# The gate projection of an encoder block: its bias as a one-row product of TensorE, its banks copied out by ScalarE, and PSUM divided four and four

## What was changed

The gate bias is held as two rows of 1024 on partitions 0 and 32, beside a block of ones that is a new input. Each gate piece starts its bank with a product of one row (ones, 1x128, by the bias, 1x512), and the eight products add onto it. TensorE waits for the three small loads before the first piece. VectorE no longer adds the bias; ScalarE copies each bank to `gates`, at given places of its order. The gate banks move from the ring `b_dve` to the ring `turns`; `b_dve` has four banks (five before) and `turns` four (three before).

```diff
--- before.py
+++ after.py
@@ -111,7 +111,7 @@
 
 def encoder_block(nc, x, norm1_g, w_in, sink_logits, pool_w, pool_scale, w_branch, w_gate, b_gate,
                   w_out, norm2_g, w_query_t, sub_keys_t, peer_u_t, peer_v2, peer_uv, norm_final_g,
-                  identity, band, bias_table, iota16, token_ids, out):
+                  identity, band, bias_table, iota16, token_ids, ones, out):
     S, D = x.shape
     TILES = S // P
     KC = D // P
@@ -513,7 +513,8 @@
         hit3 = hit.rearrange("p (n a) -> p n a", a=TOPK)
         hit_by_key = hit.rearrange("p (n a) -> p n a", a=CK)
         hT_now = take(D).rearrange("p (k n) -> p k n", k=KC)
-        gate_bias = take(2 * D)
+        gate_bias = take(D)
+        gate_ones = take(P)
         cell_gate = take(CELLS * CK).rearrange("p (r n) -> p r n", r=CELLS)
 
         region4 = keep("region4", [P, 6656])
@@ -539,7 +540,7 @@
                 if 0 <= t < TILES:
                     if kind in ("key", "gate", "out"):
                         stream_order.append((kind, t, c))
-                    if kind in ("gate", "out", "branch", "logit"):
+                    if kind in ("out", "branch", "logit"):
                         bank_order.append((kind, t, c))
                     else:
                         turn_order.append((kind, t, c))
@@ -619,8 +620,8 @@
         x1_ready, h2_ready = sem("x1_ready"), sem("h2_ready")
         sumsq1_ready, rms1_ready, rstd1_ready = (sem(n) for n in ("sumsq1_ready", "rms1_ready", "rstd1_ready"))
         x1_out, h2_out = sem("x1_stored"), sem("h2_stored")
-        b_dve = Ring(psum[0:5], sem("b_dve_full"), sem("b_dve_free"), 5)
-        turns = Ring(psum[5:8], sem("turns_full"), sem("turns_free"), 3)
+        b_dve = Ring(psum[0:4], sem("b_dve_full"), sem("b_dve_free"), 4)
+        turns = Ring(psum[4:8], sem("turns_full"), sem("turns_free"), 4)
         EXPS = QH + 1
         LOGIT_HEADS = (0, 4, 1, 5, 2, 6, 3, 7)
 
@@ -692,7 +693,7 @@
 
                 def load_hT(t):
                     if t:
-                        b_dve.filled(sp, 0, bank_at["gate", t - 1, 1])
+                        turns.filled(sp, 0, turn_at["gate", t - 1, 1])
                     sp.dma_start(hT_now, hT_d[rows(t), :].rearrange("p (k n) -> p k n", k=KC)).then_inc(hT_in, 16)
 
                 def load_stream(n):
@@ -700,7 +701,7 @@
                         return
                     if n >= SWITCH:
                         kind, t, c = stream_order[n - SWITCH]
-                        if kind == "key":
+                        if kind in ("key", "gate"):
                             turns.filled(sp, 0, turn_at[kind, t, c])
                         else:
                             b_dve.filled(sp, 0, bank_at[kind, t, c])
@@ -752,7 +753,10 @@
                 load_hT(0)
                 for n in range(SWITCH):
                     load_stream(n)
-                sp.dma_start(gate_bias, b_gate.partition_broadcast(P)).then_inc(gate_bias_in, 16)
+                for b in range(2):
+                    sp.dma_start(gate_bias[32 * b:32 * b + 1, :], b_gate[b * D:(b + 1) * D].partition_broadcast(1)
+                                 ).then_inc(gate_bias_in, 16)
+                sp.dma_start(gate_ones[0:64, :], ones).then_inc(gate_bias_in, 16)
                 load_x(0)
                 sp.dma_start(gain[:, :], norm2_g.partition_broadcast(P)).then_inc(gain2_in, 16)
                 sp.dma_start(iota_sb[:, :], iota16).then_inc(iota_in, 16)
@@ -949,12 +953,17 @@
                 def gate(t, c):
                     if c == 2:
                         pe.wait_ge(hT_in, 16 * t + 16)
+                        if t == 0:
+                            pe.wait_ge(gate_bias_in, 48)
                     weights = streamed("gate", t, c).rearrange("p (k n) -> p k n", k=KC)
-                    bank = b_dve.claim(pe, 0, bank_at["gate", t, c])
+                    bank = turns.claim(pe, 0, turn_at["gate", t, c])
+                    one = slice(32 * (c // 2), 32 * (c // 2) + 1)
+                    nc.tensor.matmul(bank[:, :], gate_ones[one, :], gate_bias[one, c % 2 * BANK:(c % 2 + 1) * BANK],
+                                     start=True, stop=False)
                     for k in range(KC):
                         last = nc.tensor.matmul(bank[:, :], hT_now[:, k, :], weights[:, k, :],
-                                                start=(k == 0), stop=(k == KC - 1))
-                    last.then_inc(b_dve.full, 1)
+                                                start=False, stop=(k == KC - 1))
+                    last.then_inc(turns.full, 1)
 
                 def expert_u(c):
                     bank = u_ring.claim(pe, 0, c)
@@ -1072,8 +1081,15 @@
                     turns.emptied(act, 0, turn_at["key", t, c])
                     act.sem_inc(scores_in, 1)
 
+                def gate(t, c):
+                    if c >= 2:
+                        after(act, merged_ready, 2 * t)
+                    bank = turns.filled(act, 0, turn_at["gate", t, c])
+                    nc.scalar.activation(gates[:, c * BANK:(c + 1) * BANK], bank[:, :], ACT.Copy
+                                         ).then_inc(turns.free, 1)
+
                 def open_gates(t):
-                    act.wait_ge(b_dve.free, 5 + bank_at["gate", t, 1] + 1)
+                    turns.emptied(act, 0, turn_at["gate", t, 1])
                     nc.scalar.activation(gates, gates, ACT.Sigmoid).then_inc(gates_ready, 1)
 
                 def weigh_experts(r):
@@ -1132,11 +1148,13 @@
                     if routed:
                         score(i - 2, 1)
                     if now:
+                        gate(i, 2)
                         probs_turned(i)
                         branch_input(i, "pool", opT)
                     if i <= TILES:
                         weigh_experts(r + 1)
                     if now:
+                        gate(i, 3)
                         branch_input(i, "attn", oT)
                     if i > TILES:
                         weigh_experts(ROUTES - 4)
@@ -1144,12 +1162,16 @@
                         score(i - 2, 2)
                     if before:
                         output(i - 1)
+                    if now:
+                        gate(i, 0)
                     if i <= TILES:
                         weigh_experts(r + 2)
                     if before:
                         measure(i - 1)
                     if routed:
                         score(i - 2, 3)
+                    if now:
+                        gate(i, 1)
                     if i == TILES:
                         weigh_experts(r + 3)
                 u_ring.open(act)
@@ -1211,16 +1233,6 @@
                         b_dve.emptied(dve, 0, bank_at["branch", t, 2 * c + b])
                         to = merged[:, c * BANK:(c + 1) * BANK]
                         nc.vector.tensor_tensor(to, to, part, ALU.add).then_inc(merged_ready, 1)
-
-                def gate(t, c):
-                    if t == 0 and c == 2:
-                        dve.wait_ge(gate_bias_in, 16)
-                    if c >= 2:
-                        after(dve, merged_ready, 2 * t)
-                    bank = b_dve.filled(dve, 0, bank_at["gate", t, c])
-                    part = slice(c * BANK, (c + 1) * BANK)
-                    nc.vector.tensor_tensor(gates[:, part], bank[:, :], gate_bias[:, part], ALU.add
-                                            ).then_inc(b_dve.free, 1)
 
                 def output(t, c):
                     if c == 0:
@@ -1465,16 +1477,7 @@
                                 branch(i - 1, c, b)
                     if now:
                         soften(i)
-                    route(i, 16, 42)
-                    if now:
-                        gate(i, 2)
-                    route(i, 42, 60)
-                    if now:
-                        gate(i, 3)
-                    route(i, 60, 84)
-                    if now:
-                        gate(i, 0)
-                    route(i, 84, 90)
+                    route(i, 16, 90)
                     if before:
                         output(i - 1, 0)
                     route(i, 90, 93)
@@ -1483,8 +1486,6 @@
                     route(i, 93, 96)
                     if before:
                         norm(i - 1)
-                    if now:
-                        gate(i, 1)
                 route(TILES, 96, 120)
                 for s in range(4 * STEPS):
                     route_step(ROUTES - 4 + s // STEPS, s % STEPS)
@@ -1552,6 +1553,7 @@
             band[kind, :, 0, g, :] -= np.eye(P, dtype=np.float32)
     return {"identity": np.eye(P, dtype=np.float32), "band": band,
             "bias_table": table.reshape(tiles * P, -1),
+            "ones": np.ones((64, P), np.float32),
             "iota16": np.tile(np.arange(TOPK, dtype=np.float32), (P, 1))}
```

## The computation

```python
def reference(x, ...):
    h = _rmsnorm(x, norm1_g[l])
    proj = h @ w_in[l]
    q, k, v, u = jnp.split(proj, [...], axis=-1)
    o_attn = _windowed_gqa(q, k, v, sink_logits[l])
    o_pool = _pool_mixer(u, pool_w[l], pool_scale[l])
    gates = jax.nn.sigmoid((h @ w_gate[l] + b_gate[l]).astype(jnp.float32)).astype(x.dtype)
    gates = gates.reshape(B, S, N_BRANCHES, D)
    merged = gates[:, :, 0] * (o_attn @ w_branch[l, 0]) + gates[:, :, 1] * (o_pool @ w_branch[l, 1])
    x = x + merged @ w_out[l]
    h2 = _rmsnorm(x, norm2_g[l])
    x = x + _peer(h2, peer_w_query[l], peer_sub_keys[l], peer_u[l], peer_v[l])
    return _rmsnorm(x, norm_final_g)
```

## The kernel as it stood

| What | Value |
|---|---|
| median of three runs | 2902.45 us |
| the profiled execution's own time | 2903.27 us |
| its span | 2901.4 us |
| TensorE busy | 2766.6 us (95%) |
| VectorE busy | 2212.2 us (76%) |
| ScalarE busy | 537.5 us (19%) |
| GpSimd busy | 1375.2 us (47%) |
| mean DMA rate | 345 GB/s |
| chain that ended last | TensorE 38%, VectorE 27%, DMA 17%, issue 7% |

### Profiler output for the unedited kernel

One profiled execution on the slowest core, in us unless ns is written; L12 is line 12 of the kernel. 1 busy time (PEld: TensorE's weight loads), 2 busy tenths in 40 slices (PEclk: granted clock), 3 DMA queues, 4 the chain that ended last, 5 costly groups with the idle time before them and its releaser, 6 DMA issues.

```text
span 2901.4 us, 23732 instructions
## 1 busy us (share of the span) xinstructions
PE 2766.6 (95%) x7160; PEld 1280.8 (44%) x7160; DVE 2212.2 (76%) x4435; ACT 537.5 (19%) x1488; POOL 1375.2 (47%) x1083
## 2 busy tenths in 40 slices
PE   7998999898899977999999999999999999999996
PEld 4654444344344433444444444444444444444442
DVE  0002278999998787688888887888888897888898
ACT  2223322213213111111111111111111111111112
POOL 1110036777777772344544554554554454454543
PEclk9999999999999989999999999999999999999998
DMA  8997676585675675699999999999999999999996
GB/s 320 381 384 296 238 275 241 193 297 181 224 280 201 241 274 216 260 406 406 405 413 412 411 405 417 415 409 418 409 414 415 419 409 419 392 416 416 409 409 259
DMA packets 198160, 1001.53 MB, mean 345 GB/s; under 512 B 35024, under 2 KB 43344, under 8 KB 92432
## 3 DMA queue, kind: packets, MB, share of 16 engines
q0 software_dynamic: 94496, 555.81, 47.3%
q1 hardware_dynamic: 87024, 410.64, 37.2%
q10 hardware_dynamic: 16512, 33.55, 3.0%
HBM read 934.89 MB, written 65.01 MB: 345 GB/s over the span
## 4 chain that ended last, share of the span: by engine, by line
PE 38%; DVE 27%; DMA 17%; issue 7%; POOL 2%; ACT 1%; DVEq 0%; SPq 0%; POOLq 0%; ACTq 0%
DMA region<-in_peer_uv,chosen 17%; PE bank L963 13%; PE bank L976 13%; PE bank L955 4%; DVE region L1416 4%; DVE region L1401 3%; PE bank L944 2%; PE bank L905 2%; POOL region L845 2%; DVE region L1445 2%; DVE region L1251 2%; PE bank L925 1%; DVE region L1362 1%; DVE again L1365 1%; DVE region L1359 1%
## 5 line engine op out<-in xcount | busy, mean ns | idle before, releaser
L845 POOL DMA_INDIRECT region<-in_peer_uv,chosen x512 | 831.5, 1624 | 940.9 <-DVE region L1416 815.7
L963 PE MATMUL bank<-region 128*128 128x512 f32 x2048 | 888.3, 594 | 9.9 <-ACT region L1098 9.0
L976 PE MATMUL bank<-region 128*128 128x512 f32 x2048 | 888.8, 594 | 9.3 <-DVE region L1433 9.3
L1401 DVE CUSTOM_DVE_ANT_0 region<-region 128x1024 f32<-128x1024 f32 x512 | 613.1, 1220 | 164.5 <-DMA region<-in_peer_uv,chosen 163.9
L830 POOL DMA_INDIRECT expert_gate_scratch<-region,cell x512 | 513.8, 1003 | 371.3 <-DVE region L1367 188.5
L1416 DVE SCALAR_TENSOR_TENSOR region<-region,coef 128x1024 f32<-128x1024 f32 x512 | 656.2, 1282 | 9.2
L976 PEld LDWEIGHTS bank<-region 128*128 128x128 f32 x2048 | 390.1, 191 | 502.9 <-issue 498.6
L963 PEld LDWEIGHTS bank<-region 128*128 128x128 f32 x2048 | 389.7, 191 | 503.4 <-issue 488.6
L1090 ACT ACTIVATE gelu<-dots 128x2 f32<-128x2 f32 x256 | 52.1, 204 | 1329.3 <-DVE dots L1401 1329.2
L955 PE MATMUL bank<-region 128*128 128x512 f32 x512 | 229.1, 601 | 6.7 <-issue 6.7
L944 PE MATMUL bank<-region 128*128 128x512 f32 x512 | 226.3, 599 | 5.9 <-ACT region L1063 5.9
(11 more groups left out here) (140 smaller groups left out, 1615.7 us busy)
## 6 DMA issues: line engine op xcount, KB each, us to landing
region<-in_w_gate SPq DMA_DIRECT2D x64, 1024.0 KB
region<-key_weight_scratch SPq DMA_DIRECT2D x64, 1024.0 KB
region<-in_peer_v SPq DMA_DIRECT2D x64, 1024.0 KB, 10.1
region<-in_peer_u_t SPq DMA_DIRECT2D x64, 1024.0 KB, 14.4
expert_gate_scratch<-region ACTq DMA_DIRECT2D x8, 4096.0 KB, 25.2
region<-in_w_out SPq DMA_DIRECT2D x32, 1024.0 KB
region<-expert_gate_scratch SPq DMA_DIRECT2D x128, 256.0 KB, 14.7
region<-in_bias_table SPq DMA_DIRECT2D x8, 1536.0 KB
```

Source lines behind the costliest of these rows:

```text
L845: pool.indirect_dma_start(rows_uv[:, n % RING, :], None, peer_uv[:, :], bass.IndirectOffsetOnAxis(chosen[:, n:n + 1], 0)).then_inc(rows_in ...
L963: last = nc.tensor.matmul(bank[:, 0:DT], u_rows[c % NU][:, k, :], h2T_dense[:, k, :], start=(k == 0), stop=(k == KC - 1))
L976: last = nc.tensor.matmul(bank[:, :], a_rows[c % NA][:, t * P:(t + 1) * P], v_rows[c % NV][:, half * BANK:(half + 1) * BANK], start=(q == ...
L1401: nc.vector.tensor_tensor_reduce(out=row, in0=row, in1=h2_now[s % 2], scale=1.0, scalar=0.0, op0=ALU.mult, op1=ALU.add, accum_out=dots[:, ...
```

## On the chip

New time over old: 1.0098, so slower.

The changed kernel takes 2931.28 us (median of four runs, 2924.65 to 2936.69), the kernel before 2901.34 us in the same comparison: ratio 1.0098, 95% interval 1.0082 to 1.0114. It is 29.9 us slower. The profiled execution took 2936.69 us with a span of 2934.9 us.

A forecast was written before the change was run, and what follows sets the result against it. TensorE was taken to set the pace until about 439 us, VectorE to about 882 us, then TensorE for the last gate tile's stage. 13.7 + 9.5 - 11 = +12 us gave 2914.5 us, range 2904 to 2922 us.

The forecast's parts named there:

- The wait for the bias: Before the first gate piece: bias loads queue behind three weight buffers, arrive near 242.5 us, and TensorE starts 9.5 us late.
- The product: Stages 0, 1, 2 and 7: each one-row product costs TensorE as much as a full one, 16 x 0.86 = 13.7 us.
- The removed adds: Stages 3 to 6, where VectorE sets the pace: 16 bias adds of 0.69 us removed, 11 us saved.
- The banks: PSUM rings: four banks for ScalarE's ring should move nothing, as stages wait for neither ring's claims.

## Review

### Why the prediction was wrong

The prediction was 2914.5 us, slower by 12 us, in a range of 2904 to 2922 us; measured were 2931.28 us, 29.9 us slower. It foresaw the direction, and both costs were where it put them. The wait was about as large as forecast. What failed were the saving of the removed adds, which was less than half of the forecast, and the price of the one-row product, a fifth too low. A stage is counted here from one tile's first branch product to the next; the adds were to pay in stages 3 to 6, the product to cost in stages 0, 1, 2 and 7.

**The main cause.** TensorE sets the pace in stages 0, 1, 2 and 7, and the change gave it work and a wait exactly there. Taking the one-row product away took 21.2 us off the changed kernel (2910.05 us), and 18.3 us where the bias was already loaded first. Loading the bias first, so that TensorE no longer waits for it, took 11.6 us off (2919.7 us), and 8.6 us where the product was already gone. Without both, the kernel took 2901.42 us, 29.9 us less than the changed kernel; the kernel before took 2904.63 us beside it, so the whole loss is gone, and what is left of the change gains about 3 us (ratio 0.9986, 0.9971 to 1.0000). The kernel before was itself at 2901.34, 2902.40 and 2904.63 us in the three sets of runs; set against it, the product is worth 20 to 22 us and the wait 11 to 13 us.

**The wait for the bias: forecast 9.5 us, measured 9.1 to 11.0 us.** The step was that the small bias loads would still queue behind three weight buffers and land near 242.5 us. They were issued by about 228 us, the last landed at 244.0 us, and the first gate product moved from 233.09 to 244.12 us. In two other kernels with the loads in the same place it started at 242.71 and 242.14 us, so this step held. The old load of 1 MB had ended VectorE's wait at 245.48 us; these starts are 1.4 to 3.3 us earlier, where 2 to 3 us were forecast. With the loads issued first, the expert part's first second-layer product came at 1150.44 instead of 1161.33 us, so the late start was not absorbed on the way, though the long run of such products behind it began only 7.9 us earlier. The Trainium skill, "DMA: Bandwidth & Descriptors", section "Queues, rings and completion order", states that each DMA engine takes the descriptors of one issuer's ring in the order of that ring. The trace agrees: a 32 KB load landed 16.28 us after its issue behind six loads of 1 MB, and once it was issued ahead of them, TensorE waited for the weights alone, until 233.5 us.

**The product: forecast 0.86 us each and 13.7 us in all, measured 1.09 us each, which makes 17.5 us for sixteen.** The step was that a product of one row is priced like a full one, since one of 16 rows took as long as one of 128. That pair was 128 columns wide, and its two forms took turns: in the kernel before, an instruction of either starts 0.20 to 0.21 us after the one ahead, while in a run of transposes, also 128x128 by 128 columns, one starts every 0.11 us. So each row of the pair may have borne a price of the change between them, and their being equal did not show it; no run separates that. With 512 columns and one row, stage 1 at full granted clock took 73.56 us against 69.18 us without the product, 1.09 us each; with a full product in its place it took 72.61 us, 0.86 us each. Beside the one-row product the weight loads start only after 0.76 us of idle time, against 0.24 us between full products. The Trainium skill, "TensorE: Matmul & The Clock Gate", section "Part 2: What happens when you issue a matmul", describes a product as streaming whose time goes by its columns. The full products agree in proportion (an instruction of 512 columns every 0.43 us, a transpose of 128 columns every 0.11 us); the one-row product does not, and here the measurement decides.

**The removed adds: forecast 11 us back, measured 5.1 us.** The step was that 16 adds of 0.69 us come off the path in stages 3 to 6. Those stages went from 443.18 to 438.05 us. Each add advanced VectorE by only 0.6 us from start to start. Of the 2.4 us of a stage, 0.4 us went to waits on the logit products and 0.7 us to two longer waits within the search, the cause of which is open. In stage 6 TensorE, busy for 99.94 of 104.98 us before, had become the limit itself: with the products it was busy for 103.12 of 104.04 us, and without them the stage took 103.17 us.

**The banks: forecast nothing, measured a little.** Divided four and four in the kernel before alone, they made it 5.2 us slower (ratio 1.0016, 1.0003 to 1.0028), with 2.3 us of it in stages 3 to 6. Without the adds, the product and the wait, the old division was no longer to be told from the new by the medians (2900.64 and 2901.42 us); in the profiles it shortened stages 3 to 6 by 1.8 us.

**What the sum left out.** The first product after the long wait took 2.04 us instead of 1.12 us; the granted clock was 0.50 (1.2 GHz) in the 5 us from its start. The kernel before started slowly too: its first gate piece took 8.72 instead of 7.13 us, so only about 1 us of this is new. Stages 1 and 7 of the profiled execution had a granted clock of 0.98, worth 1.7 us each. Stages 8 and 9 took 2.1 us more; with the bias loaded first they took 0.9 us less than before, so that is no steady cost of the change. In the profile, the gate pieces' 17.5 us, the wait's 11.0 us and the 5.1 us given back leave 5.5 us of its 28.9 us for these.

### What to carry to other kernels

Ask of each stage which engine sets its pace before moving work to one that looks idle on average: work taken from VectorE pays only in its own stages, and at most until the next engine becomes the limit; the same work on TensorE is paid in TensorE's. When a constant gets a new consumer, look at the moment that consumer first runs and at what the load queues behind; here issuing three small loads first was worth 11.6 us. Read a transfer's landing from more than one execution; here it differed by 2 us. Price a thin product by a measured product of the same columns and the same rows among the same neighbours, and look at the weight loads on either side of it.

### What the runs showed of the hardware

- A float32 product of one row by 512 columns (two instructions) cost 1.09 us in a busy TensorE, a full one of 128 rows 0.86 us, and the loading of weights stood idle beside the thin one for 0.76 instead of 0.24 us. The same 0.76 us stood before the weights of 128x64 and of 64x128 that follow full products.
- The granted clock fell while TensorE had no idle time: in stage 1 of the changed kernel a gate piece of 16 instructions took 8.83 us instead of 7.13 us, at a granted clock of 0.81, right behind short products, during which it was 1.00; the same loss stood in stage 2 of the kernel without the one-row product (100.26 against 98.69 us in a run with the clock at 1.00). It came in different stages of different runs and is part of their spread, here 1.6 to 1.7 us a time.
- A load of 32 KB, issued behind six of 1 MB on the same queue, landed 16.28 us after its issue (16.19 and 16.03 us in two other runs).
